# Mapping the queries through the key weights with the queries as the stationary operand

### What does this kernel compute?

```python
u = rms_norm(h, norm_gain[layer])
proj = jnp.einsum('bsd,de->bse', u, w_in[layer])      # q_sb, k_sb, v_sb, z_sb, q_sa, k_sa, ...
# stick-breaking branch, per block of queries (the sparse branch: the same product on its own q and k)
z = jnp.einsum('bqhd,bshd->bhqs', qb, k).astype(jnp.float32) * scale
```

### What does the change do?

`query_step` (16 products per slot, key weights stationary, 64 query columns moving) goes. `map_queries` takes the queries of a head as stationary (64 columns of the array) and moves 256 columns of key weights (both tiles `d` of the slot) past them; even and odd heads go to the two halves of the array's columns. The result, queries x model columns, fills two banks; ScalarE copies both to a new SBUF tile `mapped` (`mapped_out`), and `turn_maps` transposes it in eight 128x128 blocks into the same two banks, in the layout that `step_out` read before. On TensorE `turn_maps` stands after the score steps of the slot before (for slot 0: after one dense slot). The weights' layout in memory is unchanged.

```diff
+    mapped = at("mapped", [2, 2, 2, P], F, idx)
             def step_out(d, key):
                 t = (0 if key == "k_sb" else KT) + d
-                if d % 2:
-                    used(act, (key, d // 2))
-                else:
-                    act.wait_ge(qp_even, t // 2 + 1)
+                act.wait_ge(maps_turned, t + 1)
...
+            def mapped_out(s, key):
+                for half in range(2):
+                    n = 2 * s + half + (0 if key == "k_sb" else KT)
+                    if half:
+                        used(act, (key, s))
+                    else:
+                        act.wait_ge(half_mapped, n // 2 + 1)
+                    if n >= 2:
+                        act.wait_ge(maps_turned, n // 2 * 2)
+
+                    A(mapped[:, half, :, :, :], STEP[half][:, :].rearrange("p (a j d) -> p a j d", a=2, j=2), ACT.Copy
+                      ).then_inc(mapped_ready, 1)
...
             for s in range(8):
+                mapped_out(s, "k_sb")
                 step_out(2 * s, "k_sb")
                 step_out(2 * s + 1, "k_sb")
...
-            def query_step(d, key):
-                t = (0 if key == "k_sb" else KT) + d
-                x = arrived(pe, (key, d // 2))
-                if t >= 2:
-                    pe.wait_ge(qp_ready, t - 1)
-                for e in range(HEADS):
-                    c = slice(UNIT * (d % 2) + P * e, UNIT * (d % 2) + P * e + P)
-                    m = mm(STEP[d % 2][:, OWN * e:OWN * e + OWN], x[:, c], q[:, e, :], start=True, stop=True)
-                m.then_inc(slot_used if d % 2 else qp_even, 1)
+            def map_queries(s, key):
+                n = (0 if key == "k_sb" else KT) + 2 * s
+                x = arrived(pe, (key, s)).rearrange("p (j e d) -> p e j d", j=2, e=HEADS)
+                if n >= 2:
+                    pe.wait_ge(qp_ready, n)
+                for half in range(2):
+                    for e in range(4 * half, 4 * half + 4):
+                        o = STEP[half][OWN * (e % 2):OWN * (e % 2) + OWN, 2 * P * (e // 2 % 2):2 * P * (e // 2 % 2) + 2 * P]
+                        m = mm(o.rearrange("p (j d) -> p j d", j=2), q[:, e, :], x[:, e, :, :], start=True, stop=True)
+                    m.then_inc(slot_used if half else half_mapped, 1)
+
+            def turn_maps(s, key):
+                n = (0 if key == "k_sb" else KT) + 2 * s
+                pe.wait_ge(mapped_ready, n + 2)
+                for j in range(2):
+                    for pair in range(4):
+                        m = nc.tensor.transpose(STEP[j][:, P * pair:P * pair + P], mapped[:, pair // 2, pair % 2, j, :], ident[:, :])
+                    m.then_inc(maps_turned, 1)
...
-                        query_step(0, key)
+                        map_queries(0, key)
+                        dense_slots(keys[2:3])
+                        turn_maps(0, key)
+                        if key == "k_sa":
+                            pe.wait_ge(sb_v, 10)
+                        dense_slots(keys[3:])
                     else:
                         dense_slots(keys[:1])
-                        query_step(2 * s, key)
-                    query_step(2 * s + 1, key)
-                    if s:
+                        map_queries(s, key)
                         score_step(2 * s - 2, key)
                         score_step(2 * s - 1, key)
-                    elif key == "k_sa":
-                        pe.wait_ge(sb_v, 10)
-                    dense_slots(keys[2:] if s == 0 else keys[1:])
+                        turn_maps(s, key)
+                        dense_slots(keys[1:])
```

More of the change, by code:

```diff
@@ L207, in build @@
     gate_ready = sem("gate_ready")
-    qp_even, qp_ready, z_step = sem("qp_even"), sem("qp_ready"), sem("z_step")
+    half_mapped, mapped_ready, maps_turned = sem("half_mapped"), sem("mapped_ready"), sem("maps_turned")
+    qp_ready, z_step = sem("qp_ready"), sem("z_step")
     z_done = sem("z_done")
@@ L477, in _ @@
             for s in range(8):
+                mapped_out(s, "k_sa")
                 step_out(2 * s, "k_sa")
```

### What does the profiler show before the change?

The page is one execution under the profiler, slowest core; times in us unless marked ns, Lnnn a source line. Parts: engine busy times, 40 slices in busy tenths (PEclk is TensorE's granted clock), DMA queues, the critical chain, the costliest instruction groups (busy, mean ns, idle before and its releaser), DMA issues.

```text
span 507.8 us, 6600 instructions; the slowest of 8 cores (501.0 to 508.3 us)
## 1 busy us (share of the span) xinstructions
PE 464.5 (91%) x2606; PEld 259.9 (51%) x2606; DVE 75.8 (15%) x156; ACT 93.7 (18%) x149; POOL 6.2 (1%) x17
## 2 busy tenths in 40 slices
PE   1298899999999999999999999999999999989763
PEld 1243556555555533656666645666556566633211
DVE  1533000000010533782000011000000000011012
ACT  2621210211112532111111204221121212101000
POOL 3000000000000000000000000000000000100000
PEclk9999789999999999999999999999999999999998
DMA  8999999999999999999888847787798888799991
GB/s 192 351 338 340 341 348 341 330 334 334 348 336 343 321 287 328 330 338 350 297 281 285 267 143 270 236 267 233 277 323 279 267 270 298 254 280 344 329 354 69
DMA packets 21372, 150.50 MB, mean 296 GB/s; under 512 B 2656, under 2 KB 2656, under 8 KB 3296
## 3 DMA queue, kind: packets, MB, share of 16 engines
q1 hardware_dynamic: 20672, 148.51, 87.7%
q0 software_dynamic: 304, 1.05, 0.7%
q10 hardware_dynamic: 368, 0.53, 0.5%
HBM read 149.56 MB, written 0.52 MB: 296 GB/s over the span
## 4 chain that ended last, share of the span: by engine, by line
PE 81%; DMA 12%; SPq 4%; DVE 1%; issue 1%; ACT 0%; DVEq 0%; ACTq 0%
PE banks L752 79%; DMA raw<-weights 12%; SPq L273 3%; SPq L264 1%; PE banks L829 1%; PE banks L790 0%; DVE acc L609 0%; PE banks L915 0%; PE banks L850 0%; PE banks L872 0%; ACT junk_h L426 0%; DVE h L672 0%; DVE o_sa L652 0%; ACT relu L398 0%; PE banks L909 0%
## 5 line engine op out<-in xcount | busy, mean ns | idle before, releaser
L752 PE MATMUL banks<-raw,ut 128*64 128x512 f32 (+1 forms) x608 | 141.1, 597 | 4.0 <-DMA raw<-weights 4.0
L752 PEld LDWEIGHTS banks<-raw,ut 128*64 128x64 f32 x608 | 41.6, 140 | 75.9 <-issue 73.9
L752 PE MATMUL banks<-xt,qp 128*128 128x512 f32 (+3 forms) x256 | 72.7, 437 | 0.0
L752 PEld LDWEIGHTS banks<-q,raw 128*128 128x128 f32 x512 | 60.9, 199 | 14.9 <-issue 14.9
L752 PE MATMUL banks<-q,raw 128*128 128x64 f32 x512 | 63.1, 284 | 1.9 <-DMA raw<-weights 1.9
L752 PEld LDWEIGHTS banks<-xt,qp 128*128 128x128 f32 x256 | 42.4, 191 | 26.2 <-issue 16.9
L352 ACT ACTIVATE qp<-banks,gain 128x512 f32<-128x512 f32 x32 | 22.0, 687 | 162.2 <-PE banks L752 162.2
L411 ACT ACTIVATE au<-banks,gain 128x512 f32<-128x512 f32 x32 | 22.0, 688 | 111.8 <-PE banks L752 111.8
L752 PE MATMUL banks<-raw,mix 128*64 128x512 f32 x128 | 29.8, 598 | 9.0 <-DMA raw<-weights 9.0
L752 PE MATMUL banks<-a_sa,xs 128*128 128x512 f32 (+3 forms) x128 | 36.5, 439 | 0.0
L752 PE MATMUL banks<-a_sb,xs 128*128 128x512 f32 (+3 forms) x128 | 36.2, 436 | 0.0
(11 more groups left out here) (125 smaller groups left out, 181.0 us busy)
## 6 DMA issues: line engine op xcount, KB each, us to landing
raw<-weights SPq DMA_DIRECT2D x136, 1024.0 KB, 10.7
xs<-x_all SPq DMA_DIRECT2D x4, 1024.0 KB, 14.5
raw<-w_kix SPq DMA_DIRECT2D x1, 640.0 KB, 21.0
xo<-x_own SPq DMA_DIRECT2D x1, 512.0 KB, 6.7
xo<-x_own ACTq DMA_DIRECT2D x1, 512.0 KB, 9.9
xres<-x_res POOLq DMA_DIRECT2D x1, 512.0 KB, 11.4
fgain<-fgain_in POOLq DMA_DIRECT2D x2, 256.0 KB, 15.6
y<-hg SPq DMA_DIRECT2D x2, 256.0 KB, 2.4
```

Of the source, the lines that this page charges most:

```text
L752: return nc.tensor.matmul(out, a, b, start=start, stop=stop, skip_group_check=True)
```

### What were the times without the change?

| | before |
|---|---|
| time, median of 3 runs (lowest, highest) | 511.28 us (510.39, 513.2) |
| profiled execution: time; span of the core shown | 509.97 us; 508.3 us (cores: 501.0 to 508.3) |
| TensorE busy with matmuls (core of the page) | 464.5 us, 91% of the span |
| ScalarE busy | 93.7 us, 18% |
| read from memory | 149.56 MB, mean 296 GB/s |
| TensorE waiting for weight transfers, whole span | 17.5 us in 14 waits |
| chain that ended last, between 60 and 340 us: last wait for a weight transfer | ended at 66.17 us |
| same chain, four transposes of a 128x512 unit | 0.59 us |
| ScalarE copy of one 128x512 bank to `qp` (32 of them) | 687 ns each |
| TensorE waiting for weight transfers, 440 us to the end | 8.1 us in 8 waits |

### Faster or slower?

New time over old: 0.9641, so faster.

| | before | after |
|---|---|---|
| time, beside each other on one chip, median | 510.09 us (7 runs) | 493.61 us (4 runs) |
| ratio, 95% interval | | 0.967 (0.9644 to 0.9696) |
| the first measurement, ratio | | 0.9641 (0.9585 to 0.9698) |
| profiled execution: time; span of the core shown | 509.97; 508.3 us | 493.88; 492.3 us |
| mean of all cores' spans (second measurement) | 505.6 us | 490.2 us |

Faster by 3.3% (16.8 us of 510.09) to 3.6% (18.3 us); 10 us had been forecast. The ratios leave out executions in which one or two pairs of cores ran at a lower clock: two of the four of the first measurement, whose median of 507.87 us is therefore not used (the other two took 493.88 and 492.26 us), one of the four in the table's first row, and one of the four with the change in the k_sb phase alone.

A forecast was written before the change was run, and what follows sets the result against it. The prediction took TensorE to bound both phases, k_sb and k_sa. From 511.3 us it took off 11 us for sixteen slots and added 1 us lost at the head of k_sb: 501.3 us, between 497.5 and 505.5.

The forecast's parts named there:

- TensorE as the bound, copies hidden: Both phases: TensorE busy through whole windows; ScalarE's 32 more copies, 22 us, off the path, 1.4 us a slot under 4.54.
- The gain per slot, 0.7 us: Each of sixteen slots: products and transposes take 3.1 us against 3.79 for the old products, 11 us over sixteen.
- One microsecond lost at the head of the first phase: First slots of k_sb: they come when TensorE has just waited for transfers, so some 1 us of the gain is lost.
- The clock had been read as full from two windows: Both phases: TensorE was taken to run at full clock through whole windows; no term for a clock change.
- The time saved moves the transfer-bound end: k_sa phase and behind it: time saved moves the transfers ahead, and the transfer-bound end with them.
- the ring stands full in the second phase: k_sa phase and behind it: the slots filled by transfers were taken as full, from a share of 0.62 at 300 us.
- the ring hardly gained on TensorE: k_sb phase: transfers were to gain on TensorE, bringing four slots in 12.4 us while TensorE takes 14.2 us.
- The sum: Whole kernel: 511.3 us less 11 for sixteen slots plus 1 lost at the head of k_sb, giving 501.3 us.

### Why the change gained more than predicted

**The main cause.** TensorE bounds both phases, and the change takes 0.97 us out of each of sixteen slots, as long as TensorE waits for no transfer there: in the second phase (k_sa) 130.8 us became 123.0, 7.8 us for eight slots, on every core. The old form loaded 128 columns of fp32 key weights for every 64 moving columns and cost 113 ns an instruction, 3.63 us a slot; with half the stationary columns, and the same moving columns and count, it cost 61 ns. The new form has half as many instructions, 64 stationary and 256 moving columns, and two heads run side by side in the two halves of the array: 1.82 us, and 0.96 for eight transposes. With both heads sent to the same half, the products took 3.55 us and the whole kernel 518.75 us, slower than before the change. So the gain is the column groups'; the swap of operands is what makes room for them, and without them it loses.

The Trainium skill (TensorE: Matmul & The Clock Gate, "LDWEIGHTS (loading the stationary operand)") puts a load, in ns, at its columns divided by 1.2, whatever its rows; an estimate by it is 107 ns for 128 columns and 53 ns for 64. The 113 and 61 ns per instruction here lie 6 and 8 ns above. The Trainium skill (TensorEngine Tiling (Array Packing), "When to Use Tiling") lists this very swap, with column tiling, for a moving operand of at most 64 columns. The Trainium skill (TensorEngine Tiling (Array Packing), "Theoretical Speedup") gives up to a factor of 2 for it; the two halves took the swapped products from 3.55 to 1.82 us, a factor of 1.95.

**TensorE as the bound, copies hidden: right.** The prediction held that TensorE bounds both phases and that the new copies run beside it. ScalarE's 32 extra copies (19.1 us, 597 ns each) ended no wait of TensorE, since they run under the 4.5 us of score steps put between the products and the transposes.

**The gain per slot, 0.7 us: too small, and this is the step that failed.** It was 3.79 - (1.94 + 1.2), lengths of stretches in the timeline; from start to start the numbers are 3.63 - (1.82 + 0.96) = 0.85. The length of a stretch holds some 0.1 us in which the next already runs: 0.16 us in the old products and 0.12 in the new, which nearly cancel. The 0.2 us between the forecast's 0.65 and 0.85 are the transposes': priced from sets of four (160 ns each, 1.2 us), they came at 120 ns in a run of eight (0.96 us). Another 0.1 us is in a seam no term had: 24 dense instructions took 5.30 us ahead of the old products and 5.20 to 5.23 ahead of the new; in the run with narrow stationary key weights 16 of them took 3.48 us in place of 3.59, so this seam goes with the width of the load that follows. With 0.03 to 0.05 us at the score steps' end that makes 0.97, 7.8 us for eight slots; sixteen give 15.6 us where 11 was summed, which is 4.6 of the 6.8 us between the 10 forecast and the 16.8 measured.

**One microsecond lost at the head of the first phase: more was lost, and the clock was left out.** Cores that kept their clock took 108.3 us for the first phase before and 102.4 after: 5.9 us of the 7.8, so 1.9 us were lost where 1 was put. Of these, 1.3 are longer waits for transfers (2.9 us before, 4.1 after on those cores). The clock had been read as full from two windows, at 140 and 300 us; at the head of the phase it was not. Before, five of eight cores fell to 1.2 GHz there; after, one did, and one more ahead of the phase. A fall cost 3.2 us where half the cores had one and half none (112.3 and 109.1 us). The time is that of the slowest core, which in the profiled execution before had fallen and after had not. When both kernels were measured again beside each other, the mean core gained 15.4 us (505.6 to 490.2) and the slowest 17.2 (508.6 to 491.4). The extra 1.8 us is a narrower spread.

That this is the clock's doing is likely, not shown alone. In one execution each, 12 of 24 cores fell in this phase in the three kernels that keep the old products there (the kernel before, the same with its longest wait filled, and with the change in the second phase alone), and 2 of 32 in the four with the new ones (the change, the same again, in the first phase alone, and with both heads in one half). What in the new form keeps the clock up is open. It is not less waiting, since TensorE waited longer in the phase, 3.6 us against 2.8 in the mean. And with three extra products in the longest wait the falls came ahead of them, and the time stayed as it was (ratio 0.9997).

**The time saved moves the transfer-bound end: nearly.** The saved time was to move the transfers ahead, and the end with them. The first output-projection product to the last matmul took 40.6 us in the mean before, 42.6 after (42.0 when the change was run again). With only one phase changed it was 42.2, but with the filled wait, which changed no time, 41.5, so how much of these 1 to 2 us belongs to the change is open. The reason given, that the ring stands full in the second phase, was off: it was read from a window at 300 us, where that phase ends. After the change the transfers ran at share 1.00 from 260 to 280 us, and fell only behind the phase, to 0.73 at 300 us. A group of four slots in the first phase, 13.39 us from start to start before, took 12.44 after, and by an estimate from the 342 GB/s of the window at 140 us its 4 MB arrive in 12.3: the ring hardly gained on TensorE there any more.

**The sum.** In the two profiled executions the mean core's span fell from 504.9 to 490.4 us, and it closes: 8.5 us in the first phase, 7.8 in the second, 0.2 ahead of them, less 2.0 at the end. An estimate for the slowest core is 15.6 us from sixteen slots, less 1.9 at the head, less 1.4 at the end (42.0 against 40.6), plus 3.2 for a fall of the clock that went, 15.5 us; 16.8 were measured (15.5 to 18.2 by the interval), and the 1.3 between are not accounted for. The change in the second phase alone gave 7.3 us, in the first alone 7.9. The range given began at 497.5 us, 3.9 us above the 493.61 that came.

### What carries over to other kernels?

When fp32 products move fewer columns than their stationary operand has, look at the pitch per instruction: if it follows the stationary columns, swap the operands and put pairs side by side in the array's two halves. The swap alone returned 0.08 us of 3.63 here; the pairing paid for eight transposes and left 0.97 us a slot. Price such stretches from start to start in the timeline, and when a stage is close to its transfer rate, expect a second change of the same kind to find the transfers: with only 64 stationary columns in the old form, where a slot is shorter still, TensorE waited 7.0 us in the first phase (2.5 before).

### What had not been expected of the hardware

- In the profiled execution of the kernel before, five of eight cores ran at 1.2 GHz for 7 to 10 us at the head of the first phase, behind waits for transfers of 1.2 to 3.0 us; a core that had waited 2.0 us did not. The worst took 6.89 and 6.39 us for stretches of 3.79 and 4.54. The five had spans of 505.2 to 508.3 us, the three others 501.0 to 502.8.
- The seam between two stretches goes with the width of the stationary operand that comes next: 16 dense instructions took 3.59 us ahead of 128-column loads, 3.48 us ahead of 64-column ones.
- With 64 stationary and 256 moving columns in fp32, an instruction's mean duration is the same whether its neighbour runs in the other half of the array or in the same one (380 and 379 ns), but 256 of them keep TensorE for 30.5 us against 57.9. The mean duration in a profile doesn't show the pairing.
